# A two-layer decoder step in one kernel: the feed-forward up projections in seven block products for eight

## The diff under test

From the third step of each layer on (PLAIN = 2, so 9 of the 11 steps), the up projection of two 128-column tiles by two halves of 320 rows, over two halves of the 1024 features, is done as 7 products of sums of blocks instead of 8 products of blocks (`multiply`: 4 x 3 matmuls of 320 columns each); the seven are combined as they leave PSUM. A step has two such sets (gate and value).

- The sums of the normalised activations are formed once a layer by VectorE (`normal_x`, `x_sums`), now with rstd and the norm's weight in them, and split into high and low.
- The sums of the weights are formed in SBUF by transfers: SyncE loads a block into up to three places at once, and GpSimd issues transfers that add other blocks to them (`accum_op=ALU.add`). A set takes 14 quarters of 256 KB, 7 of them adding. The weights are laid out by quarters on the host side.
- PSUM is no longer a ring in these steps: each bank has its task. The combining is spread over ScalarE (`first_copy`, `sixth_copy`, `seventh_copy`, `block12`) and VectorE (`block11`, `block22`, `block21`).
- The down product is cut into 16 halves of 6 matmuls into single banks, put between the products. `UB` and `CB` shrink to 2 and 3 tiles.
- GpSimd's program is written out for its steps instead of looping.

```diff
--- before.py
+++ after.py
...
+        PLAIN = 2
+        FFN_UNITS = 5 + 12 + KT
...
+            def down_half(h, n, i):
+                m, f = h // 2, h % 2
+                b = bank(L, D_B[h % 3])
+                if h == 0:
+                    pe.wait_ge(yl, 2 * (NIT * L + n) + 2 + 2 * i)
+                    if n > 1:
+                        pe.wait_ge(half_added, half_count(L, n, 0, i))
+                if h >= 3:
+                    pe.wait_ge(half_added, half_count(L, n, h - 2, i))
+                if h % 4 == 0:
+                    pe.wait_ge(dlo, 4 * (NIT * L + n) + h // 4 + 1 + 4 * i)
+                for k in range(2):
+                    for a, (wt, y) in enumerate(((DH, YH), (DH, YL), (DL, YH))):
+                        mm = pe.matmul(PS[:, b, 0:HALF], wt[:, k, 128 * m:128 * m + 128],
+                                       y[:, k, f * HALF:(f + 1) * HALF],
+                                       start=(k == 0 and a == 0), stop=(k == 1 and a == 2))
+                mm.then_inc(half_down, 1)
+
+            def multiply(q, slot, x, b, start):
+                for k in range(KH):
+                    for a, (w, o) in enumerate(((WSH, BH), (WSH, BL), (WSL, BH))):
+                        mm = pe.matmul(PS[:, bank(L, b), 0:HALF], w[q][:, slot, k, :], o[:, x, k, :],
+                                       start=(start and k == 0 and a == 0), stop=(k == KH - 1 and a == 2), skip_group_check=True)
+                mm.then_inc(product, 1)
+
...
+            def step(i0, i, first=False, last=False):
+                g, v = quartets(L, i0, 0, i), quartets(L, i0, 1, i)
+                n = i0 - 1
+
+                pe.wait_ge(wl1, g)
+                if first:
+                    pe.wait_ge(free, u0 + 14)
+                    pe.wait_ge(b_lo, NB * L + 1)
+                else:
+                    pe.wait_ge(c12, g - 2)
+                multiply(0, P1, X1, A_G, True)
+                if not first:
+                    down_half(12, n - 1, i)
+                    down_half(13, n - 1, i)
+                if first:
+                    pe.wait_ge(free, u0 + 16)
+                    pe.wait_ge(b_lo, NB * L + 2)
+                else:
+                    pe.wait_ge(c11, v - 2)
+                multiply(0, P2, X2, C_B, True)
+                if not first:
+                    down_half(14, n - 1, i)
+                    end_of_values(i0 - 1, i)
+                    down_half(15, n - 1, i)
+                    pe.wait_ge(c22, v - 2)
+                    multiply(1, P3, X3, A_V, False)
+                pe.wait_ge(copy1, g)
+                pe.wait_ge(wl2, g)
+                if first:
+                    pe.wait_ge(b_lo, NB * L + 3)
+                multiply(0, P6, X6, A_G, False)
+                if first:
+                    pe.wait_ge(b_lo, NB * L + 4)
+                else:
+                    pe.wait_ge(c21, g - 2)
+                multiply(0, P7, X7, B_G, True)
+                pe.wait_ge(copyv, g)
+                if first:
+                    pe.wait_ge(b_lo, NB * L + 5)
+                multiply(0, P5, X5, A_G, False)
+                pe.wait_ge(wl1, v)
+                if first:
+                    pe.wait_ge(free, u0 + 17)
+                else:
+                    pe.wait_ge(c12, v - 2)
+                multiply(1, P1, X1, A_V, True)
+                pe.wait_ge(c11, g)
+                multiply(1, P2, X2, C_B, True)
+                if not last:
+                    down_half(0, n, i)
+                    down_half(1, n, i)
+                pe.wait_ge(wl3, g)
+                pe.wait_ge(copy7, g)
+                if first:
+                    pe.wait_ge(b_lo, NB * L + 6)
+                multiply(0, P4, X4, B_G, False)
+                if not last:
+                    down_half(2, n, i)
+                    down_half(3, n, i)
+                pe.wait_ge(c22, g)
+                if first:
+                    pe.wait_ge(b_lo, NB * L + 7)
+                multiply(0, P3, X3, A_G, False)
+                if not last:
+                    down_half(4, n, i)
+                    down_half(5, n, i)
+                pe.wait_ge(copy1, v)
+                pe.wait_ge(wl2, v)
+                multiply(1, P6, X6, A_V, False)
+                if not last:
+                    down_half(6, n, i)
+                    down_half(7, n, i)
+                if not first:
+                    pe.wait_ge(c21, v - 2)
+                multiply(1, P7, X7, B_V, True)
+                if not last:
+                    down_half(8, n, i)
+                    down_half(9, n, i)
+                pe.wait_ge(copyv, v)
+                multiply(1, P5, X5, A_V, False)
+                if not last:
+                    down_half(10, n, i)
+                    down_half(11, n, i)
...
+            def normal_x():
+                for k in range(KT):
+                    a, st = (0, 3) if k < KH else (1, 1)
+                    v.scalar_tensor_tensor(out=BR[:, a:a + st + 1:st, k % KH, :], in0=halves(X[:, k, :]),
+                                           scalar=NW[:, V_FFN + KT * L + k:V_FFN + KT * L + k + 1],
+                                           in1=halves(RB[:, :]), op0=ALU.mult, op1=ALU.mult).then_inc(b_raw, 1)
+
+            def x_sums():
+                b = 12 * L + KT
+                v.wait_ge(b_raw, b)
+                v.tensor_tensor(BR[:, X5], BR[:, X1], BR[:, X4], ALU.subtract).then_inc(b_raw, 1)
+                v.tensor_tensor(BR[:, X7], BR[:, X4], BR[:, X3], ALU.subtract).then_inc(b_raw, 1)
+                v.wait_ge(b_raw, b + 2)
+                v.tensor_tensor(BR[:, X6], BR[:, X7], BR[:, X1], ALU.subtract).then_inc(b_raw, 1)
+                v.wait_ge(b_raw, b + 3)
+                v.tensor_tensor(BR[:, X4], BR[:, X6], BR[:, X2], ALU.add).then_inc(b_raw, 1)
+
+            def rest_b(x, c):
+                v.wait_ge(b_hi, NB * L + c)
+                v.tensor_tensor(BL[:, x], BR[:, x], f32(BH[:, x]), ALU.subtract).then_inc(b_lo, 1)
+
+            def rest_w(g, q, i0, i):
+                a, e = ((0, 2), (2, 5), (5, 7))[g]
+                v.wait_ge((wh1, wh2, wh3)[g], quartets(L, i0, q, i))
+                v.tensor_tensor(WSL[q][:, a:e], WSR[q][:, a:e], f32(WSH[q][:, a:e]), ALU.subtract)\
+                    .then_inc((wl1, wl2, wl3)[g], 1)
+
+            def block11(q, i0, i):
+                v.wait_ge(product, position(L, i0, 9 if q else 2, i))
+                v.wait_ge(copy1, quartets(L, i0, q, i))
+                v.tensor_tensor(UB[:, 0, 2:2 + HALF], PS[:, bank(L, C_B), 0:HALF], CP1[:, q, :], ALU.add).then_inc(c11, 1)
+
+            def block22(q, i0, i):
+                v.wait_ge(product, position(L, i0, 14 if q else 7, i))
+                v.wait_ge(copy7, quartets(L, i0, q, i))
+                for o, x in zip(up_part(1, 1), half_part(PS[:, bank(L, A_V if q else A_G), 0:HALF], 1)):
+                    mm = v.tensor_tensor(o, o, x, ALU.subtract)
+                mm.then_inc(c22, 1)
+
+            def block21(q, i0, i):
+                v.wait_ge(product, position(L, i0 + 1, 3, i) if q else position(L, i0, 10, i))
+                v.tensor_tensor(UB[:, 1, 2:2 + HALF], PS[:, bank(L, B_V if q else B_G), 0:HALF], CPV[:, q, :],
+                                ALU.subtract).then_inc(c21, 1)
+
+            def add_half(h, n, i):
+                m, f = h // 2, h % 2
+                v.wait_ge(half_down, half_count(L, n, h, i) + 1)
+                x = X[:, m, f * HALF:(f + 1) * HALF]
+                v.tensor_tensor(x, x, PS[:, bank(L, D_B[h % 3]), 0:HALF], ALU.add).then_inc(half_added, 1)
+
...
+            def step(i0, i, first=False, final=False):
+                n = i0 - 1
+                if not first:
+                    block22(1, i0 - 1, i)
+                    add_half(10, n - 1, i)
+                    add_half(11, n - 1, i)
+                rest_down(1, n, i)
+                rest_w(2, 0, i0, i)
+                if not first:
+                    add_half(12, n - 1, i)
+                    add_half(13, n - 1, i)
+                    add_half(14, n - 1, i)
+                    block21(1, i0 - 1, i)
+                    add_half(15, n - 1, i)
+                    value_convs(i0 - 1, i)
+                v.wait_ge(tl_g, gathered(L, i0, i))
+                v.wait_ge(conv, 8 * (NIT * L + i0) + 8 * i)
+                states(0, i0, i)
+                block11(0, i0, i)
+                block22(0, i0, i)
+                rest_w(1, 1, i0, i)
+                rest_down(2, n, i)
+                if not final:
+                    add_half(0, n, i)
+                    add_half(1, n, i)
+                block21(0, i0, i)
+                if not final:
+                    add_half(2, n, i)
+                    add_half(3, n, i)
+                conv_taps(1, 0, i0, i)
+                rest_down(3, n, i)
+                if not final:
+                    add_half(4, n, i)
+                    add_half(5, n, i)
+                conv_taps(0, 1, i0, i)
+                v.wait_ge(tl_g, gathered(L, i0, i) + 1)
```

(249 more changed lines are left out.)

506 lines of the change are left out of this document (335 added, 171 removed).

## The program it belongs to

```python
def conv_ffn(h, buf, w_up, conv_w, conv_b, w_down):      # h: T x 1024
    T = h.shape[1]
    u = h @ w_up                                         # w_up: 1024 x 5632
    ue = jnp.concatenate([buf.astype(u.dtype), u], axis=1)
    c = ue[:, 0:T] * conv_w[0]
    for j in range(1, CONV_W):                           # CONV_W = 3
        c = c + ue[:, j:j + T] * conv_w[j]
    c = c + conv_b
    g, val = jnp.split(c, 2, axis=-1)                    # 2816 and 2816
    y = (jax.nn.silu(g) * val) @ w_down                  # w_down: 2816 x 1024
    return y, ue[:, -(CONV_W - 1):]
# in trunk(), for each layer:
#   x = x + y
#   y, b = conv_ffn(rmsnorm(x, norm_ffn[layer]), ...)
#   x = x + y
```

## Baseline

| before | value |
|---|---|
| median of 3 runs | 1459.51 us |
| profiled execution | 1456.2 us |
| span of its profile | 1454.5 us |
| granted TensorE clock, mean | 0.998 |
| TensorE (PE) busy | 1437.0 us, 99% |
| weight load (PEld) busy | 1396.8 us, 96% |
| VectorE (DVE) busy | 937.4 us, 64% |
| ScalarE (ACT) busy | 556.0 us, 38% |
| GpSimd (POOL) busy | 198.3 us, 14% |
| chain that ended last | PE 97%, of the span; fm_tile's matmuls 55%, the down products' 19% |
| DMA | 120.62 MB, mean 83 GB/s |

### Its profile

How to read it: one execution, slowest core, us unless ns; L and a number is a source line. 1 busy time by engine, 2 the same in 40 slices (tenths; PEclk the granted TensorE clock), 3 DMA queues, 4 the chain that set the end, 5 groups by cost and what they waited for, 6 DMA issues and landing times.

```text
span 1454.5 us, 25639 instructions
## 1 busy us (share of the span) xinstructions
PE 1437.0 (99%) x10137; PEld 1396.8 (96%) x10137; DVE 937.4 (64%) x1487; ACT 556.0 (38%) x927; POOL 198.3 (14%) x220
## 2 busy tenths in 40 slices
PE   7999999999999999999999999999999999999998
PEld 6999998999999999999999986999999999999998
DVE  4368776548666676666677757348666766666656
ACT  5155454444223233323234349244333333233225
POOL 1014220121000000000010134121000000000003
PEclk9999999999999999999999999999999999999999
DMA  6422333423222212222222310223212122221101
GB/s 239 137 62 80 111 96 129 148 93 110 88 66 78 70 45 87 87 87 76 68 70 59 109 39 2 71 87 116 87 58 87 31 84 87 87 87 58 58 12 73
DMA packets 98122, 120.62 MB, mean 83 GB/s; under 512 B 8438, under 2 KB 89644, under 8 KB 97788
## 3 DMA queue, kind: packets, MB, share of 16 engines
q1 hardware_dynamic: 97952, 119.73, 24.9%
q10 hardware_dynamic: 108, 0.03, 0.0%
HBM read 108.38 MB, written 11.95 MB: 83 GB/s over the span
## 4 chain that ended last, share of the span: by engine, by line
PE 97%; DVE 1%; ACT 0%; issue 0%; DMA 0%; ACTq 0%; DVEq 0%
PE ps L376 55%; PE ps L534 19%; PE ps L1888 8%; PE ps L387 3%; PE ps L550 2%; PE ps L401 1%; PE ps L952 1%; PE ps L1933 1%; PE ps L1946 1%; PE ps L1976 1%; PE ps L1028 1%; PE ps L985 1%; PE ps L1021 1%; PE ps L1972 0%; PE ps L1599 0%; PE ps L1957 0%
## 5 line engine op out<-in xcount | busy, mean ns | idle before, releaser
L376 PE MATMUL ps<-x_hi,w_hi 128*128 128x320 f32 x1808 | 412.8, 309 | 0.5 <-DVE seq_keys_cols L1203 0.5
L376 PE MATMUL ps<-x_lo,w_hi 128*128 128x320 f32 x1808 | 411.9, 309 | 0.0
L376 PE MATMUL ps<-x_hi,w_lo 128*128 128x320 f32 x1808 | 411.8, 309 | 0.0
L376 PEld LDWEIGHTS ps<-x_hi,w_hi 128*128 128x128 f32 x1808 | 302.1, 188 | 1.3 <-issue 0.8
L376 PEld LDWEIGHTS ps<-x_lo,w_hi 128*128 128x128 f32 x1808 | 302.4, 188 | 0.0
L376 PEld LDWEIGHTS ps<-x_hi,w_lo 128*128 128x128 f32 x1808 | 302.2, 188 | 0.0
L356 ACT ACTIVATE w_hi<-w_raw 128x1024 fp32r<-128x1024 f32 x138 | 145.0, 1059 | 401.6 <-PE ps L376 364.0
L500 DVE TENSOR_TENSOR x_res<-x_res,ps 128x640 f32<-128x640 f32 x192 | 153.8, 818 | 105.0 <-PE ps L376 42.5
L363 DVE TENSOR_TENSOR w_lo<-w_raw,w_hi 128x1024 fp32r<-128x1024 f32 x138 | 170.7, 1243 | 31.4 <-ACT w_hi L356 24.1
L785 POOL TENSOR_TENSOR tail_cols<-up_rows,ones 128x4 f32 (+1 forms) x44 | 50.1, 1139 | 792.4 <-DVE up_rows L597 792.4
L595 DVE TENSOR_TENSOR up_rows<-ps,rstd_cols 128x320 f32<-128x320 f32 x88 | 43.1, 490 | 164.6 <-PE ps L376 164.6
(11 more groups left out here) (273 smaller groups left out, 1903.2 us busy)
## 6 DMA issues: line engine op xcount, KB each, us to landing
w_raw<-in_ffn_w_up_dram SPq DMA_DIRECT2D x44, 1024.0 KB, 5.2
d_raw<-in_ffn_w_down_dram SPq DMA_DIRECT2D x22, 1024.0 KB, 5.0
w_raw<-in_gla_w_in_dram SPq DMA_DIRECT2D x12, 1024.0 KB, 6.0
seq_states<-in_state_gla_dram SPq DMA_DIRECT2D x4, 1024.0 KB, 5.3
out_gla_s_dram<-seq_states SPq DMA_DIRECT2D x4, 1024.0 KB, 8.4
w_raw<-in_gla_w_out_dram SPq DMA_DIRECT2D x4, 1024.0 KB, 5.6
w_raw<-in_att_w_q_dram SPq DMA_DIRECT2D x4, 1024.0 KB, 6.4
w_raw<-in_att_w_o_dram SPq DMA_DIRECT2D x4, 1024.0 KB, 5.2
```

The source lines that it names most:

```text
L376: mm = pe.matmul(PS[:, 2 * (u0 % 4) + f, 0:HALF], w[:, n0 % 4, k, :], x[:, k, f * HALF:(f + 1) * HALF], start=(k == 0 and a == 0), stop=(k ...
```

## Expected

The prediction took TensorE to bound every feed-forward step: 1459.5 us, less 63 for matmuls saved, plus 14 for waits on VectorE and 5 for layer starts, gave about 1415 us, range 1397 to 1466.

## Measured

New time over old: 1.0913, so slower.

The changed kernel takes 1592.87 us (median of 4 runs, 1587.21 to 1596.16) against 1459.22 us for the kernel before on the same chip: a ratio of 1.0913, 95% interval 1.088 to 1.0946. It is 9% slower.

A forecast was written before the change was run, and what follows sets the result against it.

The forecast's parts named there:

- the budget of the chain: GpSimd's longest chain, about five dependent adding transfers a feed-forward step, fits unless one takes over 7.7 us.
- The way to the other side: Adding transfers count double and weights come late: step 45 us, kernel about 1509 us; chance of slower 0.20.
- VectorE's term: VectorE, at some 85% and handing banks back in fixed order, makes TensorE wait nearly 1 us a step, 14 in all.
- The ends of the layers: Forming and splitting x sums at each layer's block-product start costs perhaps 2.5 us more, entered as 5; no end cost given.
- the matmuls saved: Each feed-forward step falls from 288 to 264 matmuls, saving 3.52 us in each of 18 steps, 63 us.
- VectorE's rests and additions: Per step, weight rests rise to 8.6 us and x additions become 16 halves at about 0.49 us.
- plain transfers of this volume fit: Weights of 7 MB a step, 8.4 million bytes with w_down, need 217 GB/s, which plain transfers would fit.

## Review

### Why the prediction was wrong

- **The main cause: sums formed by adding transfers.** Each step waited for one load and three dependent adding transfers, some 21 to 24 us, started by the last product that reads the old weights. With the same transfers overwriting instead of adding, the kernel took 1480.63 us, 112 us less than the 1592.87 us of the change. Adding 66.07 MB kept the 16 DMA engines busy for 409 us, writing the same bytes for 204 us, and 256 KB landed in 5.7 us for 3.2, 512 KB in 6.8 for 4.0. With half the bytes added in as many transfers the kernel took 1494.67 us. A page of the Trainium skill, "Collectives: The Full Stack", section "The bandwidth ceiling: the fold count and why AG ≠ RS ≠ AR", says that a ReduceScatter runs at half the rate of an AllGather because its add needs two source reads. It speaks of collectives and not of a transfer like this one; the factor of 2.0 here agrees.
- **The step that failed: the budget of the chain.** The prediction said that a chain of five dependent adding transfers fits unless one takes over 7.7 us. They took 5.7 and 6.8 us in the median, under that bound, and did not fit, though the chain that held each step had only three of them behind a load. 7.7 us is a whole step of 38.7 us divided by five. But the chain can only start when the product has let its slots go, close to the end of a step, and its result is needed where ScalarE's rounding stands, at the head of the next. The matmul that uses it comes 13 products after the slots are let go, nearly a step, and the prediction reckoned as if that were the deadline. With overwriting transfers ScalarE came to that rounding 15.1 us after the load was issued: that was the time the chain had, for a need of 21 to 24. With only that rounding and VectorE's rest moved behind the last combining of the value set, all transfers adding as before, the kernel took 1516.43 us, 76 us less.
- **The way to the other side was named and priced too low.** It was written that adding transfers read their destination and count double, for a step of 45 us and 1509 us, inside a chance of 0.20 for slower. The doubling was right; the step was 49.1 us, because the cost acted through the length of the chain and its early deadline. With no price for an adding transfer in any row, and all later work hanging on it, that chance was too small.
- **A term was missing: the clock.** Before, TensorE was never idle in these steps and its clock was 1.00. In the change it was 0.90 to 0.96 in the steps, so 264 matmuls kept TensorE busy for 42.4 us a step where the kernel without GpSimd's transfers shows 39.2. Over the whole kernel TensorE is busy for 1444.5 us with the adding transfers and 1398.9 without, for the same matmuls: 46 of the 114 us are slower matmuls, and 68 are waits before the down products (73.2 us and 4.7).
- **VectorE's term was a size, and a reason, off.** The prediction took nearly 1 us of stall a step, 14 us in all, from VectorE being 85% busy. Without any adding transfer the step was 41.28 us, 2.6 us over the 38.7 us of its matmuls, so 46 us in 18 steps. VectorE was busy for 31.0 of 41.3 us, 75%: what set the stall was one path of 11.6 us back and forth between VectorE and ScalarE, beside 9.7 us of TensorE's work. With VectorE's four taps on that path nearly taken out as well the step was 39.69 us and the kernel 1448.47 us, where it had been 1479.09 us; that this was the path and not VectorE's load, which fell by 2.8 us with it, is read from the trace.
- **The ends of the layers cost more than 5 us.** The prediction had 2.5 us at each layer's start and nothing at its end. Without GpSimd's transfers, 1479.09 us is 1396 (the 1459 us before less 63), 46 for the steps, and some 37 us. In the first layer of that kernel 8.3 us are lost from the start of the feed-forward part until late in the first block-product step, and 12.9 us from within the last one to the next layer; together 21 us, of which one step's stall of 2.6 is already counted. TensorE waits 7.0 us in a down product after the first layer's steps and 6.9 us in all in down products ahead of the block-product steps of the two layers, and its clock is 0.97 and 0.93 in these two stretches. No run changes any of this, so its cause stays open, and the second layer was not taken apart.
- **What held:** the matmuls saved (432), 18 steps x 3.52 = 63 us as the most to be had; VectorE's rests and additions (8.4 and 7.3 us for 8.6 and 7.8 expected); and that plain transfers of this volume fit: 207 GB/s at a DMA share of 0.63, for an estimated 217 GB/s.

So of the 1592.87 us, 1396 is what fewer matmuls would leave, 114 the adding transfers (68 of waiting and 46 at a lower clock), 46 the path between VectorE and ScalarE, and about 37 the ends.

### What to carry to other kernels

Give a refill its deadline at the first instruction of any in-order engine that has to wait for it, not at the matmul that uses it, and its start at the last reader of the old contents; the chain of transfers must fit between these two, not into a step. Price an adding transfer at twice the DMA time of a plain one, which is what this one cost. Work taken off an engine that was 99% busy is worth only what the longest path on the other engines and on DMA lets through.

### What the runs showed of the hardware

- An adding transfer from HBM into SBUF took 2.0 times the DMA engine time of an overwriting one from the same queue (409 and 204 us for 66.07 MB), and came as 35136 packets for 19008. At half the bytes and the same packets it took 223 us, so the cost goes mainly by bytes.
- TensorE's clock fell within the steps once it had waited. After a wait of 6.2 us that ended at 585.86 us, 6 matmuls of 320 columns took 1.97 us; further on in the same kernel 12 take 1.76 us, that is 0.88 us for 6. The granted clock of these stretches is 0.50 and 1.00, the two levels of 1.2 and 2.4 GHz (rows below). In the kernel without the transfers, where the longest waits in a step are 2.1 us, the granted clock of two steady steps was 1.00. With the rounding moved, where TensorE waits up to 2.4 us and up to 1.9 us before down halves besides, it was 0.96 to 0.97.

```profile
585.86:587.83 1.97, 1.97 (x7) 1.97 (x8) 1.14 (x3) 0.60 (x1) 1.19 (x1) 0.50 0.00 0
...
604.97:610.41 5.44, 5.44 (x39) 5.44 (x39) 3.21 (x6) 1.59 (x3) 0.04 (x1) 1.00 0.93 190
```

- A chain of overwriting transfers from GpSimd, as long as the adding one, cost nothing that could be measured: 1480.63 us with it and 1479.09 us without, with overlapping ranges (1477.91 to 1481.60 and 1477.78 to 1483.13).
